# RWKV chunk inverse: mask at the eviction, X accumulated over an identity product, XT by transposes

### Which function is being tuned?

```python
def step(S, inp):
    r_t, w_t, k_t, v_t, kk_t, a_t = inp
    sa = jnp.einsum("bhvk,bhk->bhv", S, -kk_t)
    S = S * w_t[:, :, None, :] + sa[..., None] * (kk_t * a_t)[:, :, None, :] + v_t[..., None] * k_t[:, :, None, :]
    return S, jnp.einsum("bhvk,bhk->bhv", S, r_t)
```

### What does the change do?

Y1 is now the product of the unmasked A and X, and the level's mask is applied when VectorE evicts it (two evictions, by chunk). XT is no longer kept: each level makes it by four transposes of X into columns 256 to 511 of two banks, which ScalarE copies. X's new value is accumulated in columns 0 to 255 of the same banks: an identity product of X, then XT times Y1 on top; ScalarE copies it back into X (two copies, even and odd heads). X's start is made straight from the scores in PSUM, before the rest of the scores is masked. The two LoRA products move from piece 1 to piece 0 of `prepare` and into `acc[2]`, `acc[3]`; ScalarE's parts of `prepare` move by up to one level; `outputs_by_feature` moves behind the level loop. `acc[0]`/`acc[1]` hold Y1 by chunk.

```diff
@@ TensorE
                     if piece == 0:
+                        pe.wait_ge(sem("lora_in_ready"), 2)
+                        for a in range(2):
+                            if t:
+                                pe.wait_ge(sem("exp_ready"), 4 * (t - 1) + (2, 4)[a])
+                            b = bank["wa_sum", 2 * t + a + 1] = acc[2 + a]
+                            mm(b[:, :], pcT[quad(a), 12, now], lora[quad(a), 0, :], True).then_inc(sem("lora_full"), 1)
                         rows_by_token((0, 1))
                     if piece == 1:
                         rows_by_token((2,))
-                        pe.wait_ge(sem("lora_in_ready"), 2)
-                        for a in range(2):
-                            b, former = tile("wa_sum", 2 * t + a + 1)
-                            pe.wait_ge(*former)
-                            mm(b[:, :], pcT[quad(a), 12, now], lora[quad(a), 0, :], True).then_inc(sem("lora_full"), 1)
...
                     for n in range(5):
                         if n == 0:
+                            pe.wait_ge(sem("a_ready"), 2 * t + 2)
                             pe.wait_ge(sem("inv_ready"), t + 1)
                         else:
-
-                            pe.wait_ge(sem("dx_used"), 9 * t + 2 * n - 1)
-                        for half in range(2):
-
-                            if t or n:
-                                pe.wait_ge(sem("y1_ready"), 10 * t + 2 * n + half - 1)
-                            each(acc[half], at(f"ot{n % 2}"), at("X"), half).then_inc(sem("y1_full"), 1)
-                        if n > 0:
-                            pe.wait_ge(sem("dx_used"), 9 * t + 2 * n)
-                        b, former = tile("dx_used", 9 * t + 2 * n + 1)
-                        pe.wait_ge(*former)
-                        if n == 0:
-                            pe.wait_ge(sem("xt_ready"), t + 1)
-                        for half in range(2):
-                            pe.wait_ge(sem("y1_ready"), 10 * t + 2 * n + half + 1)
-                            m = each(b, at("XT"), at("Y1"), half, half == 0)
-                        m.then_inc(sem("dx_full"), 1)
-                        if n < 4:
-                            b, former = tile("dx_used", 9 * t + 2 * n + 2)
+                            pe.wait_ge(sem("dx_used"), 10 * t + 2 * n)
+                        if t or n:
+                            pe.wait_ge(sem("y1_ready"), 10 * t + 2 * n)
+                        inverse = []
+                        for par in range(2):
+                            b, former = tile("dx_used", 10 * t + 2 * n + par + 1)
                             pe.wait_ge(*former)
-                            each(b, at("Y1"), at("XT")).then_inc(sem("dx_full"), 1)
+                            for pair in range(2):
+                                m = tp(b[:, 256 + P * pair:256 + P * (pair + 1)], R["X"][:, 256 * par + P * pair:256 * par + P * (pair + 1)])
+                            m.then_inc(sem("xt_full"), 1)
+                            inverse.append(b)
+                        for pair in range(4):
+                            for c in range(2):
+                                for par in range(2):
+                                    h = 2 * pair + par
+                                    m = mm(acc[c][quad(par), CHUNK * pair:CHUNK * (pair + 1)], at("A")(h, c), at("X")(h, c), pair == 0)
+                                if pair == 3:
+                                    m.then_inc(sem("y1_full"), 1)
+                        for par, b in enumerate(inverse):
+                            pe.wait_ge(sem("xt_ready"), 10 * t + 2 * n + par + 1)
+                            mm(b[:, 0:256].rearrange("p (a n) -> p a n", n=CHUNK), ident[:, :],
+                               R["X"].rearrange("p (h n) -> p h n", n=CHUNK)[:, par::2, :], True)
+                        pe.wait_ge(sem("y1_ready"), 10 * t + 2 * n + 2)
+                        for pair in range(4):
+                            for par, b in enumerate(inverse):
+                                for c in range(2):
+                                    m = mm(b[quad(c), CHUNK * pair:CHUNK * (pair + 1)], F["XT"][quad(par), pair, quad(c)],
+                                           F["Y1"][quad(par), pair, quad(c)], False)
+                                if pair == 3:
+                                    m.then_inc(sem("dx_full"), 1)
                         if t + 1 < NT and n < 3:
                             prepare(t + 1, n)
-                        if t >= 1 and n == 3:
-                            outputs_by_feature(t - 1)
...
+                    if t >= 1:
+                        outputs_by_feature(t - 1)
@@ ScalarE
                     for n in range(5):
                         for half in range(2):
-                            cols = slice(256 * half, 256 * half + 256)
-                            act.wait_ge(sem("y1_full"), 10 * t + 2 * n + half + 1)
-                            act.activation(R["Y1"][:, cols], acc[half][:, cols], ACT.Copy).then_inc(sem("y1_ready"), 1)
-                        if t + 1 < NT and n < 4:
-                            prepare(t + 1, n)
-                        if t >= 1 and n == 3:
-                            outputs_by_feature(t - 1)
+                            act.wait_ge(sem("xt_full"), 10 * t + 2 * n + half + 1)
+                            act.activation(R["XT"][:, 256 * half:256 * half + 256], bank["dx_used", 10 * t + 2 * n + half + 1][:, 256:512], ACT.Copy)\
+                                .then_inc(sem("xt_ready"), 1)
+                        if t + 1 < NT and n == 1:
+                            copied(t + 1, (0, 1))
+                        if t + 1 < NT and n == 2:
+                            sigmoids(t + 1)
+                            copied(t + 1, (2,))
+                            gate(t + 1)
+                        if t + 1 < NT and n == 3:
+                            key_norm(t + 1)
+                            decays(t + 1, (0,))
+                            ends(t + 1)
+                        if t + 1 < NT and n == 4:
+                            decays(t + 1, (1, 2, 3))
+                        for par in range(2):
+                            act.wait_ge(sem("dx_full"), 10 * t + 2 * n + par + 1)
+                            act.activation(R["X"].rearrange("p (h n) -> p h n", n=CHUNK)[:, par::2, :],
+                                           bank["dx_used", 10 * t + 2 * n + par + 1][:, 0:256].rearrange("p (h n) -> p h n", n=CHUNK), ACT.Copy)\
+                                .then_inc(sem("dx_used"), 1)
                         if n == 4 and t < 2:
                             act.wait_ge(sem("qkvr_stored"), total("qkvr_stored", 12))
...
+                    if t >= 1:
+                        outputs_by_feature(t - 1)
@@ VectorE
-                    masked_scores(t, "ab", 1)
-                    dve.wait_ge(sem("pm_ready"), 4 * t + 2)
-                    step(tt(by_head(R["X"]), F["ab"][:, :, 0:CHUNK], over_heads(level_one[:, :]), ALU.mult))
-                    step(tt(by_head(R["X"]), by_head(R["X"]), over_heads(eye64[:, :]), ALU.add))
-                    dve.wait_ge(sem("a_ready"), 2 * t + 2)
-                    tt(by_head(R["ot0"]), by_head(R["A"]), over_heads(level_mask[:, 1, :]), ALU.mult).then_inc(sem("inv_ready"), 1)
-                    step(tt(by_head(R["XT"]), by_head(R["A"]), over_heads(level_mask[:, 0, :]), ALU.mult))
-                    tt(by_head(R["XT"]), by_head(R["XT"]), over_heads(eye64[:, :]), ALU.add).then_inc(sem("xt_ready"), 1)
-                    dve.wait_ge(sem("xt_ready"), t + 1)
+                    for par in range(2):
+                        dve.wait_ge(sem("pm_full"), 4 * t + 1 + par)
+                        b = bank["pm_ready", 4 * t + 1 + par][:, :].rearrange("p (h n) -> p h n", n=P)
+                        step(tt(by_head(R["X"])[:, par::2, :], b[:, :, 0:CHUNK], level_one[:, :].unsqueeze(1).to_broadcast([P, 4, CHUNK]), ALU.mult))
+                    tt(by_head(R["X"]), by_head(R["X"]), over_heads(eye64[:, :]), ALU.add).then_inc(sem("inv_ready"), 1)
+                    for par in range(2):
+                        b = bank["pm_ready", 4 * t + 1 + par][:, :].rearrange("p (h n) -> p h n", n=P)
+                        tt(F["ab"][:, par::2, CHUNK:], b[:, :, CHUNK:], pair_mask[:, 1, :].unsqueeze(1).to_broadcast([P, 4, CHUNK]), ALU.mult)\
+                            .then_inc(sem("pm_ready"), 1)
                     for n in range(5):
-                        if n < 4:
-                            step(tt(by_head(R[f"ot{(n + 1) % 2}"]), by_head(R["A"]), over_heads(level_mask[:, n + 2, :]), ALU.mult))
+                        for c in range(2):
+                            dve.wait_ge(sem("y1_full"), 10 * t + 2 * n + c + 1)
+                            tt(F["Y1"][:, :, CHUNK * c:CHUNK * (c + 1)], acc[c][:, 0:256].rearrange("p (a b) -> p a b", b=CHUNK),
```

(77 more changed lines are left out.)

### What did one profiled run look like?

The page is one execution under the profiler, slowest core; times in us unless marked ns, Lnnn a source line. Parts: engine busy times, 40 slices in busy tenths (PEclk is TensorE's granted clock), DMA queues, the critical chain, the costliest instruction groups (busy, mean ns, idle before and its releaser), DMA issues.

```text
span 2427.1 us, 37786 instructions
## 1 busy us (share of the span) xinstructions
PE 2279.9 (94%) x15401; PEld 1941.0 (80%) x15401; DVE 1168.1 (48%) x1563; ACT 942.8 (39%) x1176; POOL 119.6 (5%) x177
## 2 busy tenths in 40 slices
PE   7998899999989888898899999999999998999995
PEld 6865878888877777657777777777779998999995
DVE  3267443323244587563488888898884000001001
ACT  4247332222233354264276767676763000000001
POOL 6101000000000000000000101000000000000000
PEclk9999899999999999999799999999999999999997
DMA  6320232242222000110499999999998767778663
GB/s 193 110 83 5 70 105 87 96 134 79 95 87 65 19 3 3 36 36 1 179 361 357 369 345 370 348 367 352 362 352 294 266 226 253 261 237 270 223 226 112
DMA packets 262116, 451.16 MB, mean 186 GB/s; under 512 B 8359, under 2 KB 148494, under 8 KB 261854
## 3 DMA queue, kind: packets, MB, share of 16 engines
q1 hardware_dynamic: 257216, 435.73, 51.4%
q0 software_dynamic: 4576, 13.41, 2.2%
q10 hardware_dynamic: 190, 0.05, 0.0%
HBM read 436.63 MB, written 12.52 MB: 185 GB/s over the span
## 4 chain that ended last, share of the span: by engine, by line
PE 86%; DVE 7%; ACT 5%; issue 2%; DMA 0%; ACTq 0%; DVEq 0%; POOLq 0%; SPq 0%; POOL 0%
PE bank L704 83%; PE bank L707 3%; DVE w_low L2047 2%; DVE arena L2047 1%; DVE slot L2047 1%; ACT w_high L1965 1%; DVE h_mix L2047 0%; ACT arena L1685 0%; ACT arena L1593 0%; ACT arena L1561 0%; DMA xs<-sum_rows_d 0%; ACT arena L1584 0%; ACT w_high L1529 0%; DMA sum_rows_d<-arena,idx_now 0%; DVE arena L2776 0%
## 5 line engine op out<-in xcount | busy, mean ns | idle before, releaser
L2047 DVE TENSOR_TENSOR w_low<-slot,w_high 128x2048 fp32r<-128x2048 f32 x172 | 393.6, 2291 | 333.0 <-ACT w_high L1529 265.7
L704 PE MATMUL bank<-arena 128*128 128x144 f32 (+6 forms) x2672 | 348.6, 300 | 7.2 <-DVE small L2206 2.5
L704 PEld LDWEIGHTS bank<-arena 128*128 128x128 f32 (+4 forms) x2672 | 313.5, 183 | 23.9 <-issue 11.6
L704 PE MATMUL bank<-arena,slot 128*128 128x144 f32 (+4 forms) x2368 | 311.8, 301 | 11.6 <-issue 6.8
L2047 DVE TENSOR_TENSOR arena<-arena,bank 128x512 f32<-128x512 f32 (+2 forms) x99 | 58.7, 593 | 529.4 <-PE bank L704 529.4
L704 PEld LDWEIGHTS bank<-arena,slot 128*128 128x128 f32 (+2 forms) x2368 | 288.5, 184 | 30.9 <-issue 24.0
L2047 DVE TENSOR_TENSOR w_low<-arena,w_high 128x2048 fp32r<-128x2048 f32 x105 | 240.1, 2290 | 25.8 <-ACT w_high L1965 25.1
L1965 ACT ACTIVATE w_high<-slot 128x2048 fp32r<-128x2048 f32 x108 | 206.2, 1915 | 72.0 <-PE bank L704 39.3
L704 PE MATMUL bank<-w_high,xg_high 128*128 128x512 f32 x560 | 227.3, 406 | 6.3 <-DVE w_low L2047 4.2
L704 PE MATMUL bank<-h_ffn,w_high 128*128 128x512 f32 (+1 forms) x736 | 222.7, 385 | 3.1 <-DVE h_ffn L2047 3.1
L1965 ACT ACTIVATE w_high<-arena 128x2048 fp32r<-128x2048 f32 x105 | 201.1, 1920 | 62.2 <-PE bank L704 62.2
(11 more groups left out here) (367 smaller groups left out, 3288.0 us busy)
## 6 DMA issues: line engine op xcount, KB each, us to landing
slot<-in_moe_w_up_dram SPq DMA_DIRECT2D x86, 1024.0 KB, 6.1
arena<-in_moe_w_gate_dram SPq DMA_DIRECT2D x78, 1024.0 KB, 6.4
arena<-in_moe_w_down_dram SPq DMA_DIRECT2D x64, 1024.0 KB, 5.3
slot<-in_moe_w_down_dram SPq DMA_DIRECT2D x48, 1024.0 KB, 5.3
slot<-in_moe_w_gate_dram SPq DMA_DIRECT2D x34, 1024.0 KB, 5.1
arena<-in_moe_w_up_dram SPq DMA_DIRECT2D x26, 1024.0 KB, 5.3
slot<-in_e_w_in_dram SPq DMA_DIRECT2D x12, 1024.0 KB, 5.9
slot<-in_ff_w_gate_dram SPq DMA_DIRECT2D x11, 1024.0 KB, 5.1
```

The lines of the kernel that those rows point to most:

```text
L704: return pe.matmul(o, lhsT, rhs, start=start, stop=True, skip_group_check=True)
L2047: return dve.tensor_tensor(o, a, b, op)
```

### How long did it take before?

| | us |
|---|---|
| median of 3 runs | 2428.99 (2428.95 to 2429.67) |
| profiled execution, its own time | 2429.21 |
| span of the profile | 2427.1 |
| TensorE busy in the span | 2279.9 (94%) |
| VectorE busy | 1168.1 (48%) |
| ScalarE busy | 942.8 (39%) |
| level loops with all that stands around them, 834 to 1020 us: TensorE busy | 161.5 of 186.0 |
| the same: VectorE busy | 138.1 |
| the same: ScalarE busy | 80.5 |

### Did it help?

Change in run time: +0.48%.

The changed kernel takes 2442.22 us (median of 8, 2434.85 to 2444.58) against 2429.95 us before (2427.11 to 2431.67): ratio 1.0048, 95% interval 1.0036 to 1.006. It is 12.3 us slower. The profiled execution took 2441.48 us, with a span of 2439.7 us.

What follows compares the result with a forecast made beforehand. The prediction took TensorE's level loop, with round trips to another engine in its gaps, as the critical chain. Tiles 0 to 3 summed as 5.9 + 3.7 + 3.6 - 1 = about +12 us, giving 2440 us, range 2430 to 2448.

Steps and rivals of the forecast that it cites:

- Behind the loops of tiles 0 to 2: After the level loop: squares and the copy of Z1 add some 2 us more in each of tiles 0 to 2.
- the level loops: Level loop of the inverse: about +4, +1.5 and +1.5 us in tiles 0, 1 and 2.
- Tile 3: Last token tile: query products cover the gaps, latent norm wait shrinks by some 2.5 us; near zero, -1 in the sum.
- the squares on the chain: Behind the loop: ScalarE's squares (2.3 us), hidden before, follow X's last copies and delay the copy of Z1, some 2 us.
- a wait was priced at its own length: Behind the loops of tiles 0 to 2: the added wait counted as some 2 us each, with no clock term.
- the small products: In each level: 32 records for Y1 and 32 for X at 1.05 us each, in a level of about 3.4 us.
- the 0.3 us that Y1's evictions were to leave bare: In each level: two masked evictions (0.42 us each) and latency leave about 0.3 us beyond the identity products.
- the bare wait behind level 3: Between levels 3 and 4: two ScalarE copies leave 1.15 us bare; square root, Exp and table loads add about 1 us.
- The strongest way to the other side: Around the loop: VectorE's order holds TensorE, ScalarE's additions stay hidden, time 2422 us; faster was given 0.15.

### Why the total was predicted right, by a sum that was wrong

The forecast was 2440 us, slower, and 2442.22 us was measured, a ratio of 1.0048 (1.0036 to 1.006). **The main cause of the loss is TensorE's clock.** In tiles 0 and 1 it is granted 0.50 for some 24 us each, behind a wait of 2.45 and 2.02 us that ScalarE's squares put ahead of the second Z product. With only the squares moved behind the copy of Z1 the kernel took 2427.67 us, level with the kernel before (ratio 0.9994, 0.9984 to 1.0003). The prediction had no term for the clock. **That the total came out is luck.** Behind the loops of tiles 0 to 2 it added 6 us, and 23.8 were measured. For the level loops it added 7 us, and they lost 3.8. Tile 3 lost 2.6 us. The stage grew by 17.5 us and not by 12, and a net 5 us of that came back outside it.

- **Seen rightly, priced too high: the squares on the chain.** The prediction said that ScalarE's squares (2.3 us), hidden before, would now stand ahead of the copy of Z1 and cost some 2 us in each of tiles 0 to 2. The wait is there: 2.45, 2.02 and 1.62 us, against 1.00, 1.30 and 0.73 before, so it grew by 1.5, 0.7 and 0.9 us. Tile 2 has no squares; there ScalarE loads a table (1.28 us) for a square root at that point. It has no long spell either, and its part behind the loop grew from 20.9 to 22.5 us.
- **The step that failed: a wait was priced at its own length.** In tiles 0 and 1 that same part grew by 11.0 and 11.2 us. Waits explain little of it: in tile 0 the second Z product waits 1.45 us longer and the second scores 0.46 us longer, while a wait of 1.08 us ahead of level 0 is gone. The other 10.2 us are the same work at half clock. Without the squares in the gap the part is 10.1 and 10.2 us shorter than in the changed kernel, of which that wait is only 1.7 and 1.3: about 8.4 and 8.9 us come with the clock. Two controls part clock from wait. Filling the wait with identity products, which delayed the next product in tile 0 by a further 1.7 us, made the kernel 5 to 6 us faster (2435.91 us). Doubling the squares in the kernel before, 4.8 us of wait in all, made it 21.2 us slower (2450.14 us), with two spells of 20 to 24 us.
- **Mis-sized: the small products.** The prediction took 1.05 us for 16 products of 64x64, as before, because their number stays the same. They take 0.63 us. (Its 3.15 us for the 96 records of an old level was low too: from start to start they take 3.27.) The new loops go round all four quadrants of the array, while the old ones alternated between two. With the order changed to diagonal pairs, or to eight products on one row half and then eight on the other, they took 0.91 us each; a group of the kernel before that stands alone takes 0.95 us. The Trainium skill, TensorEngine Tiling (Array Packing), Key Properties, says that different tiles can load weights and multiply in parallel. The trace agrees in so far as 16 products take 0.63 us when all four quadrants take turns and 0.91 when two do. The identity products cost more than was forecast (1.06 us, not 0.86), the transposes 0.53 us, not 0.43. A level is 2.84 us instead of the 3.4 forecast, and the 0.3 us that Y1's evictions were to leave bare in each level shows in one level each of tiles 1 and 2. The loops changed by +1.5, -2.2 and -3.1 us instead of +4, +1.5 and +1.5. Not all of that is the levels: in tiles 1 and 2 the LoRA products, split and moved, take 1.9 us by starts instead of 3.1 (why wasn't tried), and four output transposes of 0.6 us now stand behind the loop.
- **Seen rightly: the bare wait behind level 3.** The prediction had 1.15 us for the copies and about 1 us for table loads and Exp; it is 2.27 us in each of tiles 0 to 2. Not foreseen is that the clock can fall behind it: in tile 0 the next identity products take 1.99 us instead of 1.13, in tile 2 they take 1.13.
- **Not in the sum: the second scores.** Their bank comes free later, because VectorE now makes X first. TensorE waits 1.29, 1.29 and 2.08 us there, against 0.83 us. In exchange the wait of 1.08 us ahead of level 0 is gone.
- **Tile 3: -2.6 us, forecast near zero.** The wait for the latent norm fell from 3.33 to 2.30 us, where a fall by some 2.5 us was forecast, and the levels are shorter. VectorE, whose relief was to bring it, lost 8.1 us per tile and not 6.5.
- **The strongest way to the other side** was that the time would be 2422 us if VectorE's order were what holds TensorE. That isn't shown, but the structure is in fact not slower: level with the kernel before when the squares are moved, and with two more waits filled 2426.16 us, a ratio of 0.9985 (0.9975 to 0.9994).

The Trainium skill, TensorE: Matmul & The Clock Gate, Terms, puts the penalty of throttled time at its length times (1 - K/N), where K/N is the share of full clock that is granted. For 24 us at half clock that gives an estimate of 12 us. The runs show less: 8.4 and 8.9 us against the kernel with the squares moved, 10.2 us in tile 0 against the kernel before. Part of the stretch isn't bound by TensorE's clock: the second scores wait 1.29 us for VectorE behind the half-clock spell, and 2.08 us in the same kernel at full clock.

What stays open: which waits the clock falls behind. The long spells stand behind waits of 2.45, 2.02, 2.56 and 3.37 us and more, and not behind 1.62 us and less. But a wait of 2.27 us has a fall behind it in some tiles and none in others, the 3.24 us that the transposes of the latent rows wait in the kernel with the squares moved have none, and only one execution of each kernel was traced. And the stage alone is 17.5 us longer, the whole span 12.6 us. Elsewhere the granted clock differed in code that is the same in both (0.91 and 0.83 between 680 and 720 us). No experiment touched that part.

### What carries over to other kernels?

When an operation moves onto a chain that TensorE waits for, price the wait twice: its length, and what the clock may do behind it. Here waits of 2.0 and 2.5 us cost another 8 to 10 us each, while one of 1.6 us cost nothing more. Before a restructured stage is judged, compare the granted clock of both kernels in windows over the same work, and move side work such as the squares out of the one gap that matters. For small products on quadrants, let the order go round all four.

### What did the runs show of the hardware that was not expected?

- TensorE's records cover 19.92 and 20.00 of 20 us at 1.2 GHz without the clock rising. Being busy with 64x64 products didn't bring it back in either stretch. It was at full again in the next tile's scores, with sixteen 128x128 transposes just ahead.
- Where the wait was filled with 128x128 products the clock, at full when they began, stayed there. The same 64x64 products behind them then ran at 2.4 GHz (29 records in 1.08 us, against 1.64 us).
- A fall of the clock ahead of the gap isn't needed for a long spell. It was there in tiles 0 and 1 of the changed kernel; with the order of the small products changed, tile 1 was at full clock for 36 us up to a gap of 2.56 us and had the spell all the same. With a first gap of 2.27 us and a second of 1.62 or 0.73 us there was none.
- 18 float32 products of 128 columns by the full array take 4.2 us (0.23 us each), while four transposes of the same size take 0.53 us (0.13 us each).
- 16 products of 64x64 took 0.91 to 0.95 us in the orders that alternate between two quadrants and 0.63 us in the order that goes round four.
